# The last tile's router reads residual rows; its weights hold the modulation

**Trace summary.** The page is one execution under the profiler, slowest core; times in us unless marked ns, Lnnn a source line. Parts: engine busy times, 40 slices in busy tenths (PEclk is TensorE's granted clock), DMA queues, the critical chain, the costliest instruction groups (busy, mean ns, idle before and its releaser), DMA issues.

```text
span 596.3 us, 8972 instructions
## 1 busy us (share of the span) xinstructions
PE 522.9 (88%) x3523; PEld 310.2 (52%) x3523; DVE 267.4 (45%) x611; ACT 114.5 (19%) x217; POOL 83.6 (14%) x122
## 2 busy tenths in 40 slices
PE   0899999999999999999985899999999787777890
PEld 0678888888888875445553433433333233232340
DVE  5586978995451314573655232223232122101265
ACT  6521460100000452213121111111111010101021
POOL 2000502000000530211121012111112011100011
PEclk9999999999999989999977999999999899899996
DMA  8998329764343689155696599999999999999643
GB/s 298 386 426 376 106 51 133 204 243 181 140 188 140 236 315 401 37 185 178 225 390 269 217 383 417 416 414 416 418 417 416 419 416 419 415 420 360 217 200 148
DMA packets 35627, 173.46 MB, mean 291 GB/s; under 512 B 6828, under 2 KB 9036, under 8 KB 23472
## 3 DMA queue, kind: packets, MB, share of 16 engines
q1 hardware_dynamic: 27744, 153.44, 66.2%
q0 software_dynamic: 7840, 19.43, 10.1%
HBM read 164.13 MB, written 15.41 MB: 301 GB/s over the span
## 4 chain that ended last, share of the span: by engine, by line
PE 71%; SPq 13%; DMA 6%; DVE 5%; ACT 2%; issue 1%; POOL 0%; DVEq 0%; POOLq 0%; ACTq 0%
PE bank L1530 20%; PE bank L1829 12%; PE bank L1716 9%; SPq L437 7%; PE bank L1858 6%; SPq L449 5%; DMA arena<-in_w_exp 4%; PE bank L1517 4%; PE bank L1707 3%; PE bank L1572 2%; PE bank L1887 2%; PE bank L1812 2%; PE bank L1675 1%; PE bank L1669 1%; DMA arena<-in_x_prompt 1%
## 5 line engine op out<-in xcount | busy, mean ns | idle before, releaser
L1829 PE MATMUL bank<-arena 128*64 128x512 f32 x512 | 115.5, 600 | 14.1 <-DMA arena<-in_w_exp 12.8
L1530 PE MATMUL bank<-arena 128*128 128x272 f32 x512 | 120.1, 394 | 0.9 <-ACT arena L719 0.9
L1530 PEld LDWEIGHTS bank<-arena 128*128 128x128 f32 x512 | 96.4, 190 | 22.6 <-DMA arena<-in_w_in 1.7
L946 DVE TENSOR_TENSOR arena<-arena 128x16 f32<-128x16 f32 (+13 forms) x203 | 96.1, 473 | 26.7 <-ACT arena L811 14.7
L1829 PEld LDWEIGHTS bank<-arena 128*64 128x64 f32 x512 | 39.8, 138 | 87.5 <-issue 84.0
L1858 PE MATMUL bank<-arena 128*64 128x512 f32 x256 | 60.2, 612 | 12.5 <-DVE arena L1410 8.5
L1402 DVE TENSOR_TENSOR arena<-arena,bank 128x256 f32<-128x256 f32 x16 | 6.7, 421 | 113.2 <-ACT arena L901 113.2
L1716 PE MATMUL bank<-arena 128*128 128x512 f32 x128 | 56.7, 596 | 0.0
L660 POOL DMA_INDIRECT expert_rows<-arena x16 | 16.2, 1012 | 192.9 <-DVE arena L1418 192.9
L1858 PEld LDWEIGHTS bank<-arena 128*64 128x64 f32 x256 | 18.6, 139 | 43.7 <-issue 31.7
L1716 PEld LDWEIGHTS bank<-arena 128*128 128x128 f32 x128 | 23.8, 190 | 27.8 <-issue 27.4
(11 more groups left out here) (192 smaller groups left out, 488.0 us busy)
## 6 DMA issues: line engine op xcount, KB each, us to landing
arena<-in_w_exp SPq DMA_DIRECT2D x64, 1024.0 KB, 22.6
arena<-in_w_exp SPq DMA_DIRECT2D x64, 512.0 KB, 19.6
arena<-in_w_ada SPq DMA_DIRECT2D x6, 2048.0 KB, 15.1
arena<-in_w_ada SPq DMA_DIRECT2D x12, 1024.0 KB, 8.7
arena<-in_w_in SPq DMA_DIRECT2D x4, 2048.0 KB, 22.4
arena<-in_w_out SPq DMA_DIRECT2D x2, 2048.0 KB, 8.9
arena<-expert_rows SPq DMA_DIRECT2D x4, 1024.0 KB, 7.9
arena<-in_x_prompt SPq DMA_DIRECT2D x4, 512.0 KB, 5.2
```

Of the source, the lines that this page charges most:

```text
L946: link(V.tensor_tensor(out, a, b, op))
L1530: ins = mm(bk[:, 0:HTOK], w[:, k, P * f:P * (f + 1)], hT[:, k, HTOK * h:HTOK * (h + 1)], start=(k == 0), stop=(k == KT - 1))
L1829: ins = mm(out[CAP * e:CAP * (e + 1), :], x[:, 4 * h + kk, CAP * e:CAP * (e + 1)], slot[(2 * c + e) % NSLOT][h][:, kk, :], start=(h == 0 a ...
```

**Starting point.**

| what | before |
|---|---|
| median of 3 runs (lowest to highest) | 599.39 us (598.74 to 599.77) |
| the profiled execution, its span | 598.34 us, 596.3 us |
| TensorE busy | 522.9 us, 88% of the span |
| DVE, ScalarE, GpSimd busy | 45%, 19%, 14% |
| HBM traffic over the span | 301 GB/s |
| chain that ended last, by engine | PE 71%, SyncE's DMA queue 13%, DMA 6%, DVE 5%, ACT 2% |
| granted TensorE clock, 296 to 306 us and 306 to 330 us | 0.97, 0.66 of full speed |

**Reference program.**

```python
mod = jax.nn.silu(c) @ w_ada + b_ada
sh1, sc1, gt1, sh2, sc2, gt2 = jnp.split(mod[:, None, :], N_MOD, axis=-1)
...
x = x + gt1 * (merged @ w_out)
h = _rmsnorm(x, norm2_g) * (1 + sc2) + sh2
x = x + gt2 * _moe(h, w_router_group, b_router_group, w_router_expert, b_router_expert,
                   w_expert_gate, w_expert_up, w_expert_down)
...
# _moe
p_group = jax.nn.softmax((t @ w_rg + b_rg).astype(f32), axis=-1)
g_idx = jnp.argmax(p_group, axis=-1)
le = (jnp.einsum('td,gde->tge', t, w_re) + b_re).astype(f32)
...
for e in range(N_EXPERTS):
    he = jax.nn.silu(t @ w_gate[e]) * (t @ w_up[e])
    out = out + combine[:, e:e + 1] * (he @ w_down[e]).astype(f32)
```

**Modification.** For the last tile (3) TensorE transposes `x1` in place of `h2`, and the router multiplies these columns by `wr_scaled`, the router's weights times the scale of each feature. The logits are evicted with a multiplication by rstd and the addition of a bias `br_all`, which holds the shift's product with the weights; a product with ones (`cr`) sums it over the partitions. Scale and shift come as columns from four transposes of `mod_late` (`lateT`). DVE evicts the second half of the transposed rows, ahead of its pass over `h2`; its second pass, the addition of the shift, is GpSimd's for this tile, before the store of the rows. Two filler products ahead of the last transposes go. SyncE's wait for the last transposes stands ahead of one more load.

```diff
...
 ORDER = [4, 0, 1, 2, 3]
-OUT_SEQ = ["ms00", "ms01", "mc11", "hT4", "mc20", "rl4", "ms10", "ms11", "mc21", "hT0", "mc30", "rl0", "ms20", "hT1",
+OUT_SEQ = ["ms00", "ms01", "mc11", "hT4", "mc20", "rl4", "cr0", "ms10", "ms11", "mc21", "hT0", "mc30", "rl0", "ms20", "hT1",
            "ms21", "rl1", "mc31", "ms30", "ms31", "hT2", "rl2", "hT3", "rl3"]
...
     jobs += [("Y", (q, e), "a") for q in range(4) for e in range(2)]
+    jobs += [("lateT", 0, "v")]
     jobs += [("YT", (f, h), "a") for f in range(FT) for h in range(2)]
...
         if kind == "hT":
-            jobs += [("hT", (i, 0), "a"), ("hT", (i, 1), "a")]
+            jobs += [("hT", (i, 0), "a"), ("hT", (i, 1), "v" if i == ORDER[-1] else "a")]
         elif kind == "rl":
             jobs += [("rl", i, "v")]
+        elif kind == "cr":
+            jobs += [("cr", 0, "v")]
         else:
...
         br = at(115.75, NG + NE)
+        wr_scaled, wr_shift = at(128, KT, NG + NE), at(129.25, KT, NG + NE)
+        wr_sum, br_all, ones_f = at(130.5, NG + NE), at(130.75, NG + NE), at(131, P)
         logit = at(173, 5, NG + NE)
...
             sp.wait_ge(x1_stored[1], 16 * 2)
+            wait_full(sp, job("hT", (ORDER[-1], 1)))
             load_half(5, 1)
...
             sp.wait_ge(h2_stored[1], 16 * 2)
-            wait_full(sp, job("hT", (ORDER[-1], 1)))
             load(6)
...
                 power(rstd[0:n, i:i + 1], ms[0:n, i:i + 1], ms[0:n, i:i + 1], D, rstd1_ready)
+                if p == 4:
+                    pool.wait_ge(h2_part, 1)
+                    pool.tensor_tensor(h2[0][0:n, :], h2[0][0:n, :], gates[0:n, 1, :], ALU.add).then_inc(h2_ready, 1)
                 pool.wait_ge(h2_ready, p + 1)
...
                     wait_full(act, job("rl", ORDER[p - 2]))
-                for h in range(2):
+                for h in range(1 if i == ORDER[-1] else 2):
                     n = job("hT", (i, h))
...
+            n = job("lateT")
+            wait_full(dve, n)
+            done(V.tensor_copy(late_col.rearrange("p (c j) -> p c j", j=4),
+                               bank(n)[:, :].rearrange("p (c j r) -> p c j r", c=4, j=4)[:, :, :, 0]))
             mean_squares(0)
...
                 hv = h2[p % 2][0:rows, :]
+                if p == 4:
+                    V.scalar_tensor_tensor(out=hv, in0=x1[0:rows, i, :], scalar=rstd[0:rows, i:i + 1], in1=gt[0:rows, 2, :],
+                                           op0=ALU.mult, op1=ALU.mult).then_inc(h2_part, 1)
+                    return
                 stt(hv, x1[0:rows, i, :], rstd[0:rows, i:i + 1], gt[0:rows, 2, :], ALU.mult, ALU.mult)
...
                 wait_full(dve, n)
-                done(V.tensor_tensor(logit[0:rows, i, :], bank(n)[0:rows, 0:NG + NE], br[0:rows, :], ALU.add))
+                if i == ORDER[-1]:
+                    done(V.scalar_tensor_tensor(out=logit[0:rows, i, :], in0=bank(n)[0:rows, 0:NG + NE],
+                                                scalar=rstd[0:rows, i:i + 1], in1=br_all[0:rows, :],
+                                                op0=ALU.mult, op1=ALU.add))
+                else:
+                    done(V.tensor_tensor(logit[0:rows, i, :], bank(n)[0:rows, 0:NG + NE], br[0:rows, :], ALU.add))
+
+            def fold_router():
+
+                link(V.memset(ones_f, 1.0))
+                tt(wr_scaled, wr, scale_col.unsqueeze(2).to_broadcast([P, KT, NG + NE]), ALU.mult)
+                tt(wr_shift, wr, shift_col.unsqueeze(2).to_broadcast([P, KT, NG + NE]), ALU.mult)
+                V.tensor_reduce(wr_sum, wr_shift.rearrange("p k n -> p n k"), AX_X, ALU.add).then_inc(fold_ready, 1)
+
+            def last_bias():
+
+                n = job("cr")
+                wait_full(dve, n)
+                done(V.tensor_tensor(br_all, bank(n)[:, 0:NG + NE], br, ALU.add))
+
+            def turned_last():
+
+                n = job("hT", (ORDER[-1], 1))
+                wait_full(dve, job("rl", ORDER[2]))
+                wait_full(dve, n)
+                done(V.tensor_copy(h2T[0][:, 4:8, :], bank(n)[:, :].rearrange("p (k n) -> p k n", k=4)))
             modulated(4)
+            fold_router()
             mixed_in(0)
...
             logits(4)
+            last_bias()
             mixed_in(1)
...
             link(V.tensor_copy(vtok[:, :, :, 0], vt[:, :, 0:1].to_broadcast([P, 5, NE])))
+            turned_last()
             modulated(3)
...
-            def turn_rows(name, chunks):
+            def turn_rows(name, chunks, rows=mod_first):
                 for j, c in enumerate(chunks):
-                    ins = nc.tensor.transpose(bk[:, P * j:P * (j + 1)], mod_first[:, c, :], ident)
+                    ins = nc.tensor.transpose(bk[:, P * j:P * (j + 1)], rows[:, c, :], ident)
                 fill(n, ins)
...
                                 fill(n, ins)
+            pe.wait_ge(late_ready, 1)
+            turn_rows("lateT", (2, 3, 4, 5), mod_late)
             wait_emptied(pe, job("Y", (3, 1)))
...
                 p, rows = ORDER.index(i), TILES[i][1]
-                pe.wait_ge(h2_ready, p + 1)
+                if i == ORDER[-1]:
+                    pe.wait_ge(x1_ready, 2 * p + 2)
+                    rows_in = x1[:, i, :]
+                else:
+                    pe.wait_ge(h2_ready, p + 1)
+                    rows_in = h2[p % 2]
                 for h in range(2):
...
                         kk = 4 * h + k
-                        ins = nc.tensor.transpose(bk[:, P * k:P * k + rows], h2[p % 2][0:rows, P * kk:P * (kk + 1)],
+                        ins = nc.tensor.transpose(bk[:, P * k:P * k + rows], rows_in[0:rows, P * kk:P * (kk + 1)],
                                                   ident[0:rows, 0:rows])
...
                 n, bk = open_job("rl", i)
+                wait_emptied(pe, job("hT", (i, 0)))
                 wait_emptied(pe, job("hT", (i, 1)))
                 pe.wait_ge(wr_in, 32)
+                w = wr_scaled if i == ORDER[-1] else wr
                 for k in range(KT):
-                    ins = mm(bk[0:rows, 0:NG + NE], h2T[p % 2][:, k, 0:rows], wr[:, k, :],
+                    ins = mm(bk[0:rows, 0:NG + NE], h2T[p % 2][:, k, 0:rows], w[:, k, :],
                              start=(k == 0), stop=(k == KT - 1))
...
                 kind, i = step[:2], int(step[2])
-                if step == "hT3":
-                    wait_emptied(pe, job("rl", 3) + 2 - 8)
-                    keep_busy(bank(job("rl", 3) + 2), 2)
-                if kind == "hT":
+                if kind == "cr":
+                    n, bk = open_job("cr")
+                    pe.wait_ge(fold_ready, 1)
+                    fill(n, mm(bk[:, 0:NG + NE], ones_f, wr_sum, start=True, stop=True))
+                elif kind == "hT":
                     turn_tokens(i)
...
+            wait_emptied(pe, job("rl", 3) + 2 - 8)
             keep_busy(bank(job("rl", 3) + 2), 6)
...
             wait_emptied(pe, job("pos"))
+            wait_emptied(pe, job("hT", (3, 0)))
             wait_emptied(pe, job("hT", (3, 1)))
```

More of the change, by code:

```diff
@@ L235, in build @@
         st_p = small[:, 432:464].rearrange("p (r j) -> p r j", r=2)
+        late_col = small[:, 104:120]
+        shift_col, scale_col = late_col[:, 0:KT], late_col[:, KT:2 * KT]
         end_p = small[:, 32:40].rearrange("p (f k) -> p f k", k=2)
@@ L324, in build @@
         h_act, h_dve, h_shifted = sem("h_act"), sem("h_dve"), sem("h_shifted")
+        fold_ready, h2_part = sem("fold_ready"), sem("h2_part")
         u_row_ready, u_biased = sem("u_row_ready"), [sem("u_biased_act"), sem("u_biased_dve")]
```

**Outcome.** Faster: a run takes 0.56% less time than it did.

| what | before | after |
|---|---|---|
| median of 9 runs on the same chips | 598.74 us | 595.83 us |
| ratio, with its 95% interval | 1 | 0.9944 (0.9921 to 0.9967) |
| the profiled execution, its span | 598.34 us, 596.3 us | 595.67 us, 593.9 us |

The kernel became 2.9 us faster where 4.1 were forecast. Single executions of one and the same kernel lie up to 4 us apart (before: 597.08 to 601.20), so the trace of one of each is read stage by stage. The last five rows belong to the experiments.

A forecast was written before the change was run, and what follows sets the result against it. TensorE's output products bound the kernel up to about 296 us, then a dependency chain over the last tile to the expert loop. Sum: 599.4 - 4.7 (earlier logits) + 0.6 (added TensorE work) = 595.3 us, range 593.6 to 597.6.

The forecast's parts named there:

- The last router: Last tile's router on TensorE: 1.95 us, as the previous router took with the same shapes, where it took 3.09 before.
- the wait of the last router for its transposed rows: Between the last tile's transposes and its router: an eviction of 0.7 us, its halves on two engines, and 0.1 of hand-over.
- the end of the router before: On TensorE ahead of the last tile's transposes: the previous router ends at 299.5 us (297.57 + 1.95), and they start then.
- the logits come 7.6 us after tile 2's transposes: End of the last tile's router: logits at about 303.3 us instead of 307.99, 4.7 us earlier.
- The sum: Whole kernel: 599.4 us, less 4.7 for earlier logits, plus 0.6 for added TensorE work, gives 595.3 us.
- GpSimd's addition: Last tile's shift, ahead of the row store: 1.3 to 2.5 us, delaying the store and last prefetches by about 2 us.
- The setup: Four transposes and one small product on TensorE, about 0.6 us; three small early DVE passes, under 0.69 each, expected hidden.
- spare time of the DMA engines: Loads between 306 and 330 us: DMA engines 0.72 busy, so some 6 of these 24 us are spare.

**Why the prediction was nearly right, and which terms were off.**

The forecast was 595.3 us from 599.4, a gain of 4.1. Measured were 595.83 from 598.74, a gain of 2.9, inside the range of 593.6 to 597.6 and on the forecast side. The interval of the ratio covers gains of 2.0 to 4.7 us, so the times alone do not tell the two apart; which terms were off is read from the stages of one trace of each kernel.

The main cause of the gain: the last tile's logits no longer wait for squares, rstd and two passes over 1,024 columns. From the start of tile 2's transposes to those logits the kernel needs 9.02 us instead of 12.30, and the expert loop, with the weights' stream behind it, starts sooner. The loop began 32.37 us after those transposes instead of 35.37. It is shown by holding the logits back in the changed kernel, with ten small DVE passes ahead of their reading: they came 4.06 us later, the loop began 3.26 us later, and the ratio to the kernel before went from 0.9944 to 0.9995, so the gain was gone.

- The last router was priced at 1.95 us, "since the engine now idles less". That step failed, and it is the largest miss. TensorE did idle less from tile 2's transposes to that router (2.08 us instead of 3.31), but the router took 3.01 us: there were still two holes of about 1.05 us, one ahead of each of the last two routers, and the granted clock fell from full to one half inside the last one. With one filler product in each hole the clock stayed at full and the router took 1.95 us.
- Two smaller terms were taken too short: the wait of the last router for its transposed rows, reckoned as an eviction of 0.7 us and a hand-over of 0.1, and the end of the router before. TensorE stood still for 1.08 us between the last transposes and the router, and the router before ended 0.15 us later after its transposes than in the kernel before (it began 2.03 instead of 1.88 after them). With the router's 1.06 and the wait's 0.28 these come to 1.49 us. By the forecast the logits come 7.6 us after tile 2's transposes (303.3 - 295.69); they came at 9.02, 1.4 later, the other terms being a little shorter.
- The sum had no term for DVE's passes behind the logits. They were nearly unchanged, but hid a cost. DVE's passes to the counting product took 7.74 us instead of 7.39, as a pass of 20 columns that a GpSimd memset ran beside took 0.94 us, and 0.64 before. GpSimd's addition, reckoned at 1.3 to 2.5 us, took 2.36 and ended at 306.60 us, 0.2 behind the logits' eviction and just ahead of the first pass that it could hold up (306.64). With filler products in TensorE's two holes the logits came 1.07 us sooner, and that pass fell into the addition: DVE's passes took 8.80 us, and all but 0.13 us of the gain was gone by the start of the loop. With the fillers and the addition back on DVE they took 7.36.
- The setup (four transposes, a product with ones, three small DVE passes) was priced at 0.6 us. That was right in size (0.69 in the stage from the `Y` products to tile 2's transposes, 0.72 with the setup alone), but partly by luck, as it was not right in place: the four transposes fell into a wait of TensorE, and the cost was 0.47 us in the GLU's products, which the sum did not have (0.18 of it is a wait for ScalarE; the rest is open), and some 0.2 for the product with ones. The three small DVE passes were hidden.
- GpSimd's addition was to delay the row store and the loads behind it by about 2 us, into spare time of the DMA engines. The store came 2.27 us later (9.76 us after tile 2's transposes instead of 7.49), and the room was there: the DMA engines ran dry near 325 us instead of 321, and the loop began at 329.50. With the shift added by DVE the row store started 1.17 us sooner, and the loop only 0.18, which DVE's passes and the logits explain.

Open is a difference of about 1 us. With the setup alone, and the last tile on its old way, the kernel was 0.19% (0.02 to 0.35%) faster than before although its logits came no sooner. In its traced execution the clock came back earlier ahead of the loop, filler matmuls of 5.49 us took 4.28, and the loop began 1.53 us sooner; but that execution was the fastest of its twelve. With fillers and DVE's addition together the loop began 1.56 us sooner than in the changed kernel, and the time was no better (0.9968, 0.9953 to 0.9983). Its traced execution lost 1.70 us to a lower clock in the last products, and was still faster than the median. How often either happens was not measured.

**What to carry to other kernels.**

Work taken off a chain pays where the next stage starts from it, but each product on that chain must be priced at the clock that it will get: look for holes in TensorE's timeline ahead of it. Filling them is worth a trial, not a sure gain: here it brought the router from 3.01 to 1.95 us, and no gain in the time was measured (ratio to the kernel before 0.9939 with the fillers, 0.9968 with DVE's addition as well, 0.9944 without either). Work moved to GpSimd is not out of the way because GpSimd is idle: look at which small DVE passes will run beside it, now and after the next improvement. And where executions scatter by several us, compare stages between marks that both traces have.

**What the runs showed of the hardware.**

- A small DVE pass can be held up to the end of a GpSimd instruction. The `TENSOR_SCALAR` over 128x20 elements took 0.18 us with GpSimd at rest, and 0.64 (before), 0.94 (after) and 1.14 us (after, with filler products in TensorE's waits) when one of GpSimd's memsets of 0.98 us ran beside it; it ended within 0.03 us of the end of a memset each time. Ten `TENSOR_TENSOR` passes with two inputs from SBUF ran through the same memsets at 0.356 us each; one of 20 columns took 1.04 us beside GpSimd's addition, and 0.18 without it. The Trainium skill, "SBUF — State Buffer", section "Who interferes with whom", puts `tensor_scalar` among the instructions that can take the port pair shared with GpSimd; these times agree.
- In the kernel after, two waits of TensorE of 1.00 and 1.08 us among transposes and products of 36 columns were followed by the fall of the granted clock from 1.00 to 0.50 in the window 303 to 304 us, although TensorE had been busy for all of 300 to 301 between them; with 1 us of filler in each it stayed at 1.00 until the window 315 to 316 us.
